# A hybrid SSD and attention layer on eight cores: from token-major to feature-major

### Which function is being tuned?

```python
def token_mixers(x, ...):
    proj = einsum('bld,de->ble', x, w_in)
    z, xbc, dt_raw, q, k, v = split(proj)
    xbc = silu(causal_conv_width_4(xbc)); new_conv = last 3 rows of the conv input
    y = ssd_scan(...) + d_skip * xs; y = gated_rms_norm(y, z, ssm_norm_w)
    o = band_attention or window_step_attention(q, k, v, alibi, sinks)
    return einsum('ble,ed->bld', concat([y, o]), w_out), new_conv, new_ssm, new_k, new_v

def trunk_layer(x, ...):
    mix, ... = token_mixers(x, ...)
    h = layer_norm(alpha * x + mix, ln1_g, ln1_b)      # over the 1024 features of a token
    return layer_norm(alpha * h + swiglu(h, w_gate, w_up, w_down), ln2_g, ln2_b)
```

### What was edited?

x, y and the residual stream are kept with features on partitions (the host transposes). The steps `xt` and `ht` are gone: tiles from 2 on get `xT` by a casting DMA, and tile 1's x is loaded once in f32 into `hb[1]` and cast by ScalarE and VectorE (steps `x1`). Sums over features are made by one reduction (VectorE), squares (ScalarE) and folds (GpSimd), followed by a matmul with a matrix of 1/1024, which sums over partitions and spreads the result (`sm`, `tm`). The root is taken as exp(-0.5 ln v) on ScalarE; VectorE applies the first norm, chunk by chunk (`n1`), GpSimd the second (`n2`). The output projection holds weights stationary and moves 128 tokens, and the down projection holds weights stationary and moves 512 tokens. The ring has 7 slots, the down weights are 11 pieces and not 12, and the scratch for GpSimd's DMA descriptors is set to 8192 bytes. The extra matmuls for the k, v and convolution outputs are gone: those are copied from the projections' banks.

```diff
-NPC, RING = 43, 6
+NPC, RING = 42, 7
+DN_FROM = (0, 6, 11, 17, 22)
-    nc = bass.Bass("TRN2", target_bir_lowering=False)
+    nc = bass.Bass("TRN2", target_bir_lowering=False, dynamic_dma_scratch_size=8192)
-    x_d = din("x", [TALL, 1024])
+    x_d = din("x", [LAST, 128, 8, 512])
...
 projections(t)
+            if t == NT:
+                return tail_of + last2[0] + last2[1] + [("sm", u, 0), ("sv", u, 0)] + n1
+            out = [("kvh", t, 0), ("q", t, 0)] + tail_of + [("q", t, 1)] + last2[0] + [("k", t, 0)] + last2[1]
+            out += [("v", t, 0), ("dt", t, 0), ("hal", t, 0)]
+            out += [("sm", u, 0), ("sv", u, 0)]
...
+            for i in range(4):
+                out += [("x", t, i)] + n1[2 * i:2 * i + 2]
...
+            return out + [("z", t, 0), ("z", t, 1)]
...
 pe_program, output projection
-                    for dh in range(2):
+                    for c in range(8):
                         for kc in range(8):
-                            m = e.matmul(bank(k + dh), mix[par][:, kc, :], wout[:, kc, dh * 512:(dh + 1) * 512],
+                            m = e.matmul(pair(k)[:, cols(c)], wout[:, kc, cols(c)], mix[par][:, kc, :],
                                          start=kc == 0, stop=kc == 7)
 first norm
-                    for b in range(4):
-                        m = e.transpose(pt[:, cols(b)], hb[t % 2][b][:, cols(i)], ident_f)
+                        e.matmul(bank(k), mean_r, ss1[:, 0, :].bitcast(F32R), start=True, stop=True)
+                        e.matmul(bank(k + 1), mean_r, ss1[:, 1, :].bitcast(F32R), start=True, stop=True).then_inc(pe_sm, 1)
 gate/up
+                                if j == 0 and up == 0:
+                                    e.wait_ge(act_n1, no("n1", t, kc) - no("n1", t, 0) + 8 * (t - 1) + 1)
 down
-                            m = e.matmul(pt[:, 0:256], act_b[:, f, cols(b)], w_, start=f == 0, stop=f == 21)
+                        m = e.matmul(pt, slot_f[slot_of(t, w)][:, k, :], act_b[:, f, :], start=f == 0, stop=f == 21)
...
 act_program
+                if st == "x1" and i % 2 == 0:
+                    e.wait_ge(d_x[i // 2], 16)
+                    e.copy(out=xT[:, i, :], in_=hb[1][:, i, :]).then_inc(act_x1, 1)
...
+                elif st == "sv":
...
+                    e.activation(out=sq[:, 0:w], in_=sq[:, 0:w], func=AF.Ln).then_inc(act_ln, 1)
+                    e.wait_ge(act_ln, n)
+                    e.activation(out=bank(k + 1)[:, 0:w], in_=sq[:, 0:w], func=AF.Exp,
+                                 scale=-0.5).then_inc(act_rstd, 1)
...
 dve_program
-                    stats(h, ln1[ix(t, i)], dve_l1, l1n[0])
+                        e.tensor_reduce(out=(ss1[:, 0, cols(i)] if t else ss_s[:, 0, :]).bitcast(F32R),
+                                        in_=src.rearrange("p c l -> p l c"), axis=AX.X, op=ALU.add).then_inc(dve_sum1, 1)
+                elif st == "n1" and t:
+                    h, k = hb[t % 2][:, i, :], BK[("sm", t, 0)]
+                    e.tensor_tensor(out=h, in0=h, in1=bank(k), op=ALU.subtract).then_inc(dve_n1, 1)
...
+                    e.scalar_tensor_tensor(out=h, in0=h, scalar=ag1[:, i:i + 1], in1=bank(k + 1), op0=ALU.mult,
+                                           op1=ALU.mult).then_inc(dve_n1, 1)
...
 end of the last tile
+                ORDER += dn + [("tm", LAST, 0), ("tv", LAST, 0)]
+                for c in range(0, 8, 2):
+                    ORDER += [("n2", LAST, c), ("n2", LAST, c + 1), ("n3", LAST, c), ("n3", LAST, c + 1)]
```

More of the change, by code:

```diff
@@ L172, in build @@
         rrs = [sb(f"rrs{i}", [128, 2]) for i in range(2)]
[L174 to L194, removed]
+        sq = sb("sq", [128, 1024])
+        sq2 = sb("sq2", [128, 512])
+        ss1 = sb("ss1", [128, 2, 512])
+        ss2 = sb("ss2", [128, 2, 512])
+        run = sb("run", [128, 2, 512])
+        mean2, rstd2 = run[:, 0, :], run[:, 1, :]
+        mean_w = sb("mean_w", [128, 128])
+        ag1 = sb("ag1", [128, 8])
+        ab1 = sb("ab1", [128, 8])
+        tails = [sb(f"tail{j}", [128, 8, 3]) for j in range(2)]
+        early = hb[0][:].rearrange("p c t -> p (c t)")
+        decay_e = early[:, 0:1024].rearrange("p (h l) -> p h l", h=8)
+        MT_e = [early[:, 1024 + 512 * i:1536 + 512 * i].bitcast(BF16).rearrange("p (h l) -> p h l", h=8)
+                for i in range(2)]
         def ix(t, b):
@@ L301, in mixer_slots @@
                 steps.pop()
-            for k in range(len(blocks) + 3):
-                s_ = []
+            for k in range(len(blocks) + 2):
+                s_ = [("sm", 0, 0), ("sv", 0, 0), ("n1", 0, 0)] if t == 1 and k == 3 else []
                 for st, lag, half in steps:
@@ L335, in first_projections @@
             return out
[L337 to L341, removed]
+        ORDER = [("w0", 0, 0)] + [("x1", 1, c) for c in range(8)]
         for t in range(1, NT + 1):
[L343 to L361, removed]
+            ORDER += first_projections() if t == 1 else projections(t)
+            if t < NT - 1:
+                ORDER.append(("xb", t + 1, 0))
             conv = []
@@ L438, in build @@
                 XN[(t, c)] = n
+        N1, n = {}, 0
+        for st, t, i in ORDER:
+            if st == "n1":
+                n += 2 if t else 4
+                N1[(t, i)] = n
+        roots_before, n = {}, 0
+        for st, t, i in ORDER:
+            n += st == "sv"
+            if st == "os":
+                roots_before[(t, i)] = n
+        N2, n = {}, [0, 0]
+        for st, t, i in ORDER:
+            if st == "n2":
+                j = t == LAST and i % 2
+                n[j] += 2
+                N2[(t, i)] = n[j]
         LOADS, load_no = [], {}
         for it in range(1, NT + 1):
-            for t, ws in ((it, {1: FIRST, 2: SECOND}.get(it, range(P_G))), (it - 1, range(P_G, NPC))):
+            for t, ws in ((it, {1: FIRST, 2: SECOND}.get(it, STEADY)), (it - 1, range(P_G, NPC))):
                 if 1 <= t < NT:
@@ L451, in cast_here, with ends_in @@
             return t == 1 and w not in AHEAD
+        def ends_in(w):
+            last = min(16 * (w - P_D) + 15, 175)
+            c, f = last // 22, last % 22
+            return c, 4 * c + sum(f >= k for k in DN_FROM[1:])
         def last_use(t, w):
@@ L629, in pool_program @@
-                    e.dma_start(out=wscr[i][:, 0:c], in_=wp_d[i][:, 0:c]).then_inc(kept(i), 16)
+                    e.dma_start(out=wscr[i], in_=wp_d[i]).then_inc(kept(i), 16)
                 elif st == "ld":
                     load_cast(i)
-                elif st == "kvo":
-                    e.wait_ge(act_kvo, no("kvo", t))
+                elif st == "v" and t in (0, LAST):
+                    e.wait_ge(act_kvo, 1 if t == 0 else 2)
+                    e.wait_ge(dve_kvo, 1 if t == 0 else 2)
@@ L691, in claim, with held @@
                 return ks[0]
-            rot = {"dense": 0, "pair": 0, "ht": 0, "dn": 0, "gu": 0}
+            def held(ks, until):
+                for k in ks:
+                    released[k] = until
+            rot = {"dense": 0, "pair": 0, "gu": 0}
             def dense(key, n=1, of=4):
@@ L744, in pe_program @@
                 elif st == "z":
[L745 to L747 removed]
                     piece_here(e, t, P_Z + i)
[L749 removed]
+                    sl = slot_k[slot_of(t, P_Z + i)]
                     for b in range(0, nb, 2):
@@ L769, in pe_program @@
                         m.then_inc(pe_q if st == "q" else pe_x, 1)
-                    if st == "x" and t in (0, LAST):
-                        pt = dense(("tail", t, i))
-                        for kc in range(8):
-                            m = e.matmul(pt[:, 0:256], x_of(t, kc, nb - 1), sl[:, kc, :], start=kc == 0, stop=kc == 7)
-                        m.then_inc(pe_tail, 1)
                 elif st == "xc":
-                    if i == 0:
-                        for c in range(4):
-                            e.wait_ge(*EV[("xt", t, c)])
                     piece_here(e, t, P_X + i // 2)
-                    sl = slots[slot_of(t, P_X + i // 2)]
+                    sl = slot_k[slot_of(t, P_X + i // 2)]
                     pt = dense(("x", t, i), 1, 2)
@@ L878, in pe_program @@
                     e.wait_ge(dve_MT, no("MT", t, i))
-                    e.matmul(pt, ident_b, xsD_of(t, par), start=True, stop=False)
+                    e.matmul(pt, ident_b, xsD[par], start=True, stop=False)
                     for h in range(8):
@@ new lines, in pe_program @@
+                elif st == "sm":
+                    k = two(("sm", t, i), 0, True)
+                    last_os = no("os", t, 3) if t else no("os", 0, i)
+                    e.wait_ge(dve_sum1, last_os)
+                    e.wait_ge(pool_sq1, 3 * last_os)
+                    if t:
+                        e.matmul(bank(k), mean_r, ss1[:, 0, :].bitcast(F32R), start=True, stop=True)
+                        e.matmul(bank(k + 1), mean_r, ss1[:, 1, :].bitcast(F32R), start=True, stop=True).then_inc(pe_sm, 1)
+                    else:
```

(99 more changed lines are left out.)

612 lines of the change are left out of this document (274 added, 338 removed).

### What did one profiled run look like?

One profiled execution on the slowest core, in us unless ns is written; L12 is line 12 of the kernel. 1 busy time (PEld: TensorE's weight loads), 2 busy tenths in 40 slices (PEclk: granted clock), 3 DMA queues, 4 the chain that ended last, 5 costly groups with the idle time before them and its releaser, 6 DMA issues.

```text
span 1688.6 us, 32081 instructions; the slowest of 8 cores (1677.9 to 1688.6 us)
## 1 busy us (share of the span) xinstructions
PE 1560.1 (92%) x11058; PEld 954.5 (57%) x11058; DVE 978.6 (58%) x1502; ACT 598.9 (35%) x974; POOL 485.8 (29%) x506
## 2 busy tenths in 40 slices
PE   2779799899999999999999999999999999997996
PEld 2544455577446754576446754576446754575455
DVE  1468456484666747485656647485656637485214
ACT  1466332333333433344333433344333433344110
POOL 0101133112920155012900164012900165013803
PEclk9889899999999999999999999999999999999998
DMA  9888479854663255623663345623663345512642
GB/s 223 157 178 130 90 152 216 183 116 160 193 191 101 100 174 164 180 79 130 198 194 87 115 159 173 169 86 122 195 192 90 109 155 163 168 70 82 200 132 105
DMA packets 69766, 248.23 MB, mean 147 GB/s; under 512 B 8246, under 2 KB 8630, under 8 KB 69148
## 3 DMA queue, kind: packets, MB, share of 16 engines
q1 hardware_dynamic: 55376, 196.86, 36.2%
q0 software_dynamic: 13936, 48.78, 15.7%
q10 hardware_dynamic: 300, 0.55, 0.1%
HBM read 244.64 MB, written 39.87 MB: 168 GB/s over the span
## 4 chain that ended last, share of the span: by engine, by line
PE 83%; DVE 6%; issue 4%; DMA 3%; ACT 2%; POOL 1%; ACTq 1%; SPq 0%; DVEq 0%; POOLq 0%
PE bank L952 36%; PE bank L984 16%; PE bank L767 8%; PE bank L922 6%; PE bank L754 3%; PE bank L931 2%; DMA sb_cf<-cf 2%; PE bank L852 1%; DMA sb_slot<-wp 1%; PE bank L837 1%; PE bank L841 1%; PE bank L796 1%; PE bank L872 1%; DVE sb_l_st L1213 1%; PE bank L783 1%
## 5 line engine op out<-in xcount | busy, mean ns | idle before, releaser
L952 PE MATMUL bank<-sb_hT,sb_slot 128*128 128x512 bf16 x2816 | 610.7, 379 | 2.3 <-DVE sb_hT L1427 1.4
L952 PEld LDWEIGHTS bank<-sb_hT,sb_slot 128*128 128x128 bf16 x2816 | 274.7, 98 | 332.1 <-issue 3.0
L984 PE MATMUL bank<-sb_slot,sb_act 128*128 128x256 bf16 x2816 | 332.5, 274 | 12.3 <-DMA sb_slot<-wp 5.6
L984 PEld LDWEIGHTS bank<-sb_slot,sb_act 128*128 128x128 bf16 x2816 | 272.6, 98 | 59.3 <-issue 20.2
L1447 DVE TENSOR_TENSOR sb_act<-sb_sgf,bank 128x512 bf16<-128x512 f32 x176 | 118.2, 683 | 260.9 <-PE bank L952 254.6
L1282 DVE SCALAR_TENSOR_TENSOR sb_F<-sb_pre,sb_cf,sb_F 128x512 f32<-128x512 bf16 x192 | 248.1, 1292 | 16.9 <-ACT sb_F L1078 3.3
L1179 ACT ACTIVATE sb_sgf<-bank 128x512 f32<-128x512 f32 x176 | 105.1, 597 | 403.6 <-PE bank L952 360.7
L593 POOL TENSOR_TENSOR sb_hb<-sb_hb,sb_cf 128x1024 f32<-128x1024 f32 x61 | 152.1, 2494 | 25.7 <-ACT sb_hb L1190 25.1
L767 PE MATMUL bank<-sb_xT,sb_slot 128*128 128x512 bf16 x704 | 158.4, 382 | 0.0
L595 POOL TENSOR_TENSOR sb_hb<-sb_hb,sb_cf 128x1024 f32<-128x1024 f32 x61 | 151.9, 2490 | 8.7
L645 POOL TENSOR_SCALAR sb_rms<-sb_rss 128x2 f32<-128x2 f32 x33 | 6.3, 190 | 412.3 <-ACT sb_gn L1151 412.3
(11 more groups left out here) (233 smaller groups left out, 1843.9 us busy)
## 6 DMA issues: line engine op xcount, KB each, us to landing
sb_slot<-wscr SPq DMA_DIRECT2D x286, 512.0 KB, 4.4
sb_hb<-x SPq DMA_DIRECT2D x32, 512.0 KB, 10.0
y<-sb_hb POOLq DMA_DIRECT2D x32, 512.0 KB, 3.8
sb_slot<-wp POOLq DMA_DIRECT2D x26, 512.0 KB, 9.7
wscr<-sb_slot SPq DMA_DIRECT2D x26, 512.0 KB, 8.0
sb_slot<-wscr SPq DMA_DIRECT2D x28, 384.0 KB, 6.0
sb_hT<-x POOLq DMA_DIRECT2D x28, 256.0 KB, 9.5
wscr<-wp POOLq DMA_DIRECT2D x13, 512.0 KB, 12.9
```

The costliest lines, as they stand in the source:

```text
L952: m = e.matmul(pt, sl[:, kc, cols(jj)], hT[:, kc, :], start=kc == 0, stop=kc == 7)
L984: m = e.matmul(pt[:, 0:256], act_b[:, f, cols(b)], w_, start=f == 0, stop=f == 21)
```

### How fast was the old version?

| what | us |
|---|---|
| device time, median of 3 runs (1689.67 to 1691.1) | 1689.91 |
| the profiled execution: its span, first to last instruction, slowest core (the 8 cores: 1677.9 to 1688.6) | 1688.6 |
| TensorE busy, share of the span | 1560.1 (92%) |
| VectorE, ScalarE, GpSimd busy | 978.6, 598.9, 485.8 |
| share of TensorE in the chain that ended last | 83% |
| one tile to the next, starts of the gate/up stretches in the chain (624.73 and 813.59) | 188.9 |
| last gate/up stretch: start, length; from its end to the end of the span | 1556.03, 76.15; 56.4 |
| VectorE product of 128x512 f32 with a bank as an operand, one (L1447) | 0.683 |
| VectorE bn_stats of all blocks (L1213) | 81.7 |
| GpSimd product of 128x1024 f32, one (L593) | 2.494 |
| TensorE, extra matmuls for the k, v and convolution outputs, 128x256 (L773 4.1 and 4.1, L802 1.9 and 1.0) | 11.1 |
| first wait in the chain, constants on SyncE's queue: start, length | 6.02, 27.59 |

### What was predicted before the run?

TensorE was taken to bound the kernel, busy 1560.1 of 1688.6 us. Busy time about -85, idle time -27, last tile's first norm +24, tail +11 and steady tiles +15 sum to -62: 1628 us, range 1600 to 1668.

### Faster or slower?

Change in run time: +1.3%.

The changed kernel took 1712.25 us (median of 4 runs, 1709.22 to 1713.21), the kernel before 1690.33 on the same chip: ratio 1.0127, 95% interval 1.0112 to 1.0142. It is slower by 22 us, where 62 us less were forecast.

A forecast was written before the change was run, and what follows sets the result against it.

The forecast's parts named there:

- Down in wide matmuls, -32 us: Down projection: 1408 matmuls of 512 columns at 0.217 us instead of 2816 of 256, sample included, save 32 us.
- The output projection, +8 us: Output projection: from 120.6 us to 2112 narrow matmuls at 0.061 us each, adding 8 us.
- The strongest way to the other side: Narrow output matmuls at 0.098 us, +78; first norm delays gate/up, +35; about 1740 us; chance of slower 0.06.
- The transposes, -63 us and 27 of waits: TensorE's transposes end, 63 us less busy time; idle time ahead of them and at the start goes, 27 us less.
- the chains stay behind other matmuls: Condition for shorter tiles: the new norm chains stay hidden behind other TensorE matmuls; no size of its own.
- First norm in the steady tiles, +15 us: Steady tiles: VectorE's first norm may stick out past the x and z products by a few us each, +15 in all.
- First norm of the last tile, +24 us less the 14 that went: Last tile: nothing covers the first norm, +24 us; 14.0 us of idle time ahead of transposes goes.
- The end, +11 us: After the last tile's down: 38 us of matmuls and about 29 of chain and store against 56.4, +11.
- The start, about -13: Idle time of 9.2 us ahead of transposes and about 4 at the start goes, part of the -27 of waits.
- the extra products, -11: The extra k, v and convolution products on TensorE go, saving 11 us.

### Why was the prediction wrong?

The forecast was 1628 us, 62 less than before; measured were 22 more (1712.25 against 1690.33 us, ratio 1.0127). The main cause of the outcome is that the new norms put chains of VectorE, ScalarE and GpSimd where TensorE must wait for them, in three places. With the copy of the mixed block put ahead of the norm's square, and both norms of the last tile left out, the kernel took 1645.89 us, 0.972 of the kernel before (0.9696 to 0.9743): the same matmul forms, 66 us less than the changed kernel. The kernel before paid for its norms too, 12.8 us after its last down matmul and 14.8 ahead of its last gate/up; what the change added is some 25 us of waiting in the mixer, 10 at the first norm and 19 at the end of the last tile, against 30 saved elsewhere. Part by part:

**Down in wide matmuls, -32 us: wrong, next to nothing.** This was the largest mis-sized term. It divided the busy time of the 256-column form by its count, 0.118 us. From start to start it is less; the timeline of the kernel before, with down and then the output projection:

```profile
890.89 3.76 PE L984 MATMUL bank<-sb_slot,sb_act 128*128 128x256 bf16 x33 [0.46 <-DVE sb_act L1447]
894.49 0.31 PE L821 MATMUL bank<-sb_dtA,sb_cf 128*128 128x32 f32 x2
...
969.83 3.62 PE L922 MATMUL bank<-sb_wout,sb_mix 128*128 128x512 bf16 x16
973.28 7.07 PE L767 MATMUL bank<-sb_xT,sb_slot 128*128 128x512 bf16 x32
```

The 33 matmuls take 3.60 us to the start of the next instruction, 0.109 each, but are booked with 3.76. In the changed kernel:

```profile
885.20 3.83 PE L967 MATMUL bank<-sb_act,sb_slot 128*128 128x512 bf16 x17 [0.36 <-DVE sb_act L1488]
888.87 0.30 PE L805 MATMUL bank<-sb_dtA,sb_cf 128*128 128x32 f32 x2
...
963.79 3.74 PE L906 MATMUL bank<-sb_mix,sb_wout 128*128 128x128 bf16 x64
967.36 3.62 PE L765 MATMUL bank<-sb_xT,sb_slot 128*128 128x512 bf16 x16
```

17 wide ones take 3.67 us, 0.216 each: twice as much for twice the columns, so by this pace the wide form saves 0.4 us a tile. The busy time counts the end of a group while the next one already runs, 0.16 us for each, and narrow short groups look dear; busy time over count is not the pace. With down done again as 256-column matmuls four tiles took 759.8 us against 759.9. The Trainium skill's page "TensorE: Matmul & The Clock Gate" (section "Wait — 56ns, not 53.3ns?") states that at 2.4 GHz back-to-back matmuls of N columns start N/2.4 GHz and about 2.5 ns apart, 215.7 ns for 512 columns; an estimate from this for 256 columns is 109 ns. The two traces agree (216 and 109). The Trainium skill's page "Perfetto Trace Analysis" (section "Identifying the Most-Contended Engine") says that matmul busy time is no good measure of how near the peak a kernel is, because pipelined instructions look smaller in the trace. That busy time misleads holds here too, but the other way: the 33 matmuls are booked with 3.76 us and take 3.60.

**The output projection, +8 us: right in kind.** A block of 64 narrow matmuls takes 3.57 us from start to start, one of 16 wide ones 3.45, which makes 4 us for 33 blocks. With the wide form put back the kernel took 1707.2 us, 5 less than the changed kernel and 8 less by the ratios to the kernel before (1.0079 and 1.0127), part of which is the clock. So the term was 4 to 8 us. The strongest way to the other side that the prediction named, 0.098 us for each weight load, did not happen: one matmul and load took 0.056.

**The transposes, -63 us and 27 of waits: about right in TensorE's time, not in the kernel's.** They took 6.9 us of a steady tile: 5.4 from start to start, where their busy time is 6.7, and 1.5 of waits. Of the 14.0 us of idle time ahead of the f32 transposes 7.5 stood in the last tile, and only 1.0 in four steady tiles. Of the 6.9, the new sums and the output projection take back 1.7, so 5.2 should have been left. A tile went from 189.5 to 190.0 us: nothing was left.

**What the prediction did not see: the mixer (it held only that the chains stay behind other matmuls).** The square of each down chunk went onto ScalarE ahead of the copy that feeds the output projection. Since it waits for a busy VectorE, TensorE stood for 2.1 to 2.3 us in each tile from the third on, 15.4 us in the whole run. In four of these six tiles the next projection took 5.4 us and not 3.7 (in the one looked at, at a granted clock of 0.69). With the copy put first a tile took 185.9 us, 3.6 less than before the change, and the last mixer was 5.4 us shorter. This is where most of the steady gain had gone: some 25 us, of which 16.4 in four steady tiles, 2.9 in the next and 5.4 in the last mixer. Of the 5.2 us that should have been left of the transposes, 1.6 are still missing with the copy put first; its trace has 15.3 us of waits on TensorE in four tiles, and the kernel before 10.8 besides those at the transposes, which explains 1.1 a tile.

**First norm in the steady tiles, +15 us: did not come.** Between 616 and 1376 us gate/up waited 1.2 us in all; in this trace the z and x products covered the chain.

**First norm of the last tile, +24 us less the 14 that went: right in kind.** The 14 are the waits ahead of the transposes. It takes 23.1 us from the last output projection to unbroken gate/up, where the kernel before took 14.8 with its transposes in it. Leaving it out took 14.1 us away. The stage grew by 15.7, of which 5.4 are the mixer's wait, so 10.3 are the norm's.

**The end, +11 us: too small, it is +18.9.** The forecast had 29 us of chain and store after the last matmul; there were 35.9. GpSimd's four chunks are some 10 us of computing (two products of 1.27 us for each). They took 22.8, as GpSimd waits for ScalarE before it issues each store, and only then begins the next chunk. Leaving the second norm out took 29.9 us away.

**The start, about -13, and the extra products, -11: half of it came, -12.8 together.** The second gate/up stretch began 7.6 us earlier on the slowest core, and the tile that lost the extra products was 5.2 us shorter. The first of the two is rough, since the same start varies by 10 us from core to core.

So the forecast failed from two sides: a saving of 32 us that was next to nothing, and some 25 us of waiting in the mixer behind a square that no term held. These are two thirds of the distance; the rest is the end (8 too small), the start and the extra products (11 too large), the transposes' busy time (1.3 a tile too large) and new short waits (1.1 a tile), less the 15 us of first norm that did not come. None of this rest was tested by itself. A better order of the stores at the end was not tried.

### What carries over to other kernels?

Price a matmul by its start-to-start time inside a group, and not by busy time over count: only then compare a wide form with a narrow one. When work moves from the bottleneck engine to others, look for what their order of steps now holds back: a new step that isn't needed soon can stand ahead of one that the bottleneck waits for, and moving it behind is a small edit. A reduction over the whole tile ends the overlap by blocks, and its full length shows at the end of the last tile.

### What did the runs show of the hardware?

A wait of 2.29 us on TensorE in the middle of an otherwise full stretch was followed by a granted clock of 0.69 for 5.4 us, so the wait cost 4 us and not 2.3. It is not so after each such wait: on the same core two projections after waits of 2.29 us took 3.7 us, as they do without a wait. What decides stays open. VectorE's product of 128x512 with both operands in SBUF, at the end of the changed kernel, took 0.69 us while GpSimd computed nothing and 1.56 to 1.94 in most cases beside GpSimd's products; once it kept its 0.69, and GpSimd's product beside it took 1.77 and not 1.27.
